# A decoder trunk in fp32 on one core: the identity is multiplied with itself in TensorE's waits at the seams between stages

**Trace summary.** The page is one execution under the profiler, slowest core; times in us unless marked ns, Lnnn a source line. Parts: engine busy times, 40 slices in busy tenths (PEclk is TensorE's granted clock), DMA queues, the critical chain, the costliest instruction groups (busy, mean ns, idle before and its releaser), DMA issues. The chain is left out here.

```text
span 2931.5 us, 45334 instructions
## 1 busy us (share of the span) xinstructions
PE 2790.3 (95%) x17422; PEld 2348.7 (80%) x17422; DVE 1961.5 (67%) x3104; ACT 1240.4 (42%) x2235; POOL 344.1 (12%) x273
## 2 busy tenths in 40 slices
PE   8999988979999999999999989799989999999998
PEld 6888777868888888788878868699968888887886
DVE  6644455665899999636599851355548999996365
ACT  4333255732454444322456732455443444443322
POOL 0000083230000000000000010455401000000000
PEclk9999998989999999999999989899999999999999
DMA  4333262523312221544423431522042122224444
GB/s 175 115 115 115 76 216 54 151 97 133 138 65 87 87 87 72 194 157 147 149 93 109 147 120 44 192 89 89 17 151 110 65 87 87 73 86 180 154 145 146
DMA packets 149933, 337.81 MB, mean 115 GB/s; under 512 B 35889, under 2 KB 69873, under 8 KB 139121
## 3 DMA queue, kind: packets, MB, share of 16 engines
q1 hardware_dynamic: 129056, 316.30, 30.9%
q10 hardware_dynamic: 20688, 18.94, 2.0%
HBM read 250.07 MB, written 85.10 MB: 114 GB/s over the span
## 5 line engine op out<-in xcount | busy, mean ns | idle before, releaser
L1592 DVE TENSOR_TENSOR ffn_a_lo<-ffn_a_raw,ffn_a_hi 128x512 fp32r<-128x512 f32 x76 | 52.5, 691 | 202.3 <-ACT ffn_a_hi L1474 202.3
L1686 POOL TENSOR_TENSOR ffn_down_rstd<-ffn_down_rstd,ffn_down_power 128x1 f32<-128x1 f32 x15 | 16.4, 1096 | 1326.2 <-DVE ffn_down_rstd L1621 1326.2
L1474 ACT CAST ffn_a_hi<-ffn_a_raw 128x512 fp32r<-128x512 f32 x76 | 47.3, 623 | 290.2 <-PE ffn_down_acc L1519 269.8
L745 DVE TENSOR_TENSOR even_in_w_lo<-even_in_raw_left,even_in_w_hi 128x512 fp32r<-128x512 f32 x80 | 49.9, 685 | 88.2 <-ACT even_in_w_hi L670 88.2
L1519 PE MATMUL ffn_down_acc<-two_hi,ffn_a_hi 128*128 128x512 f32 x320 | 99.4, 392 | 3.2 <-DVEq L1586 2.8
L1519 PE MATMUL ffn_down_acc<-four_hi,ffn_a_hi 128*128 128x512 f32 x320 | 98.5, 389 | 3.1 <-DVEq L1586 3.1
L633 PE MATMUL even_in_acc<-even_in_w_hi,even_x_hi 128*128 128x512 f32 x256 | 99.6, 389 | 0.0
L634 PE MATMUL even_in_acc<-even_in_w_lo,even_x_hi 128*128 128x512 f32 x256 | 99.6, 389 | 0.0
L635 PE MATMUL even_in_acc<-even_in_w_hi,even_x_lo 128*128 128x512 f32 x256 | 99.6, 389 | 0.0
L1519 PE MATMUL ffn_down_acc<-two_lo,ffn_a_hi 128*128 128x512 f32 x320 | 99.1, 391 | 0.0
L1519 PE MATMUL ffn_down_acc<-two_hi,ffn_a_lo 128*128 128x512 f32 x320 | 99.0, 391 | 0.0
(11 more groups left out here) (704 smaller groups left out, 8762.9 us busy)
## 6 DMA issues: line engine op xcount, KB each, us to landing
ffn_w_raw<-in_ffn_up SPq DMA_DIRECT2D x42, 1024.0 KB, 4.9
ffn_down_w_raw<-in_ffn_down SPq DMA_DIRECT2D x80, 512.0 KB, 3.8
ffn_a_raw<-hidden SPq DMA_DIRECT2D x84, 256.0 KB, 4.0
hp<-even_in_stage SPq DMA_DIRECT2D x13, 1024.0 KB, 4.4
even_out_w_raw<-in_ev_w_out SPq DMA_DIRECT2D x22, 512.0 KB, 3.9
hidden<-even_mixed SPq DMA_DIRECT2D x22, 512.0 KB, 2.6
ffn_w_raw<-in_od_w_qkv SPq DMA_DIRECT2D x11, 1024.0 KB, 5.8
hidden<-odd_mixed SPq DMA_DIRECT2D x22, 512.0 KB, 2.6
```

The source lines that it names most:

```text
L745: dve.tensor_tensor(w_lo[:, p % 2, k], source(i)[:, k], f32(w_hi[:, p % 2, k]), ALU.subtract).then_inc(lo_ready, 1)
L1474: act.copy(a_hi[:, s], a_part(2 * i + s, s, hf)).then_inc(hi_ready, 1)
L1592: dve.tensor_tensor(a_lo[:, s], a_part(k, s, hf), f32(a_hi[:, s]), ALU.subtract).then_inc(lo_ready, 1)
L1686: pool.tensor_tensor(rstd[:, t], rstd[:, t], power[:], ALU.pow).then_inc(rstd_done, 1)
```

**Timings so far.**

| | before |
|---|---|
| time, median of 3 runs | 2934.87 us (2931.83 to 2936.24) |
| the profiled execution's own time | 2933.28 us |
| its span in the profile | 2931.5 us |
| mean granted clock of TensorE | 0.981 |
| PE busy | 2790.3 us, 95% |
| DVE busy | 1961.5 us, 67% |
| ACT busy | 1240.4 us, 42% |
| POOL busy | 344.1 us, 12% |

**Computes.**

```python
def _even_mixer(x, positions, w_in, w_out):
    hproj = x @ w_in
    ...
    ya = _rms(_retention(qa, ka, _heads(va, RET_HEADS).astype(F32)))
    ...
    yb = _merge(_dilated_attention(qb, kb, _heads(vb, DIL_HEADS))).astype(x.dtype)
    return jnp.concatenate([ya, yb], -1) @ w_out

def _odd_mixer(x, w_in, conv_w, a_log, dt_bias, norm_w, w_out):
    hproj = x @ w_in
    qkv = jax.nn.silu(_causal_dwconv(hproj[..., :3 * GDN_W], conv_w))
    ...
    o = _rms(_gated_delta_rule(q, k, v, beta, g)) * norm_w.astype(F32)
    o = (_merge(o) * jax.nn.silu(gate.astype(F32))).astype(x.dtype)
    return o @ w_out

def _conv_ffn(x, w_up, conv_w, conv_b, w_down):
    hproj = _causal_dwconv(x @ w_up, conv_w) + conv_b
    gate, val = hproj[..., :D_FF], hproj[..., D_FF:]
    return (jax.nn.silu(gate) * val) @ w_down

def reference(x, ...):
    for layer in range(DEPTH):
        ...
        x = _layernorm(DN_ALPHA * x + mix, ln1_g[layer], ln1_b[layer])
        ffn = _conv_ffn(x, ffn_w_up[layer], ffn_conv_w[layer], ffn_conv_b[layer], ffn_w_down[layer])
        x = _layernorm(DN_ALPHA * x + ffn, ln2_g[layer], ln2_b[layer])
    return x
```

**Patch.** A helper issues a fixed number of matmuls of the 128x128 fp32 identity with itself, each of which opens and closes its own accumulation, into a PSUM region that holds nothing needed at that time. It is called in TensorE's program at the stages' starts and ends, in front of or between existing waits. In some places a wait is added ahead of it, for the bank that it writes or so that it begins after a certain step.

```diff
+def keep_busy(pe, to, ident, count):
+    for _ in range(count):
+        pe.matmul(to, ident[:], ident[:], start=True, stop=True)
 # project_tokens (odd_gate), end
+            pe.wait_ge(acc_free, 2 * n_tiles + 1)
+            keep_busy(pe, acc[:, 0, 0, 0:P], ident, 14)
 # project_pairs (even_in), start and end
+            keep_busy(pe, acc[:, 1, 3, 0:P], ident, 40)
+            pe.wait_ge(hi_ready, 1)
+            keep_busy(pe, acc[:, 1, 3, 0:P], ident, 8)
             for h in range(2):
                 for k in range(KD):
                     plain(h, k)
             for g in range(GROUPS):
                 for i in range(ORDER):
                     product(g, i)
+            pe.wait_ge(added, 3 * HALF_T * GROUPS)
+            keep_busy(pe, banks(GROUPS - 1, ORDER - 2)[:, 3, 0:P], ident, 11)
 # ffn_up (both), end
+            pe.wait_ge(c21_done, W - 1)
+            keep_busy(pe, result(W, 0)[:, 0:P], ident, 12)
 # project_out, start; not first: even_out alone
             pe.sem_inc(step_done, 2)
+            if not first:
+                keep_busy(pe, acc[:, HALF_T - 1, 1, 0:P], ident, 48)
+                pe.wait_ge(hi_ready, 2)
+                keep_busy(pe, acc[:, HALF_T - 1, 1, 0:P], ident, 8)
 # project_heads (odd_out), start
+            keep_busy(pe, acc[:, HALF_T - 1, 1, 0:P], ident, 8)
 # retention: first chunk (not prev), and end
             def body(n, s, prev, one, two):
+                if not prev:
+                    keep_busy(pe, t_ps[:, 0], ident, 4)
                 pe.wait_ge(rot_done, 2 + 2 * n + 2)
...
                 mm.then_inc(scores_done, 1)
+                if not prev:
+                    keep_busy(pe, t_ps[:, 2 * H], ident, 14)
                 pe.wait_ge(qk_rot, 2 + 2 * n + 2)
...
             by_chunks(pe, body)
+            pe.wait_ge(dq_copied, TT)
+            keep_busy(pe, t_ps[:, 2 * H], ident, 38)
             output(TT - 1)
+            keep_busy(pe, t_ps[:, 2 * H], ident, 8)
 # dilated: start, and the last two turned tiles
+            keep_busy(pe, pt_ps[:, 0], ident, 16)
             score(0)
+            keep_busy(pe, pt_ps[:, 0], ident, 16)
             score(1)
...
             for t in range(TT):
-                pe.wait_ge(y_done, t + 1)
                 if t == TT - 2:
                     pe.wait_ge(o_copied, 2 * UNITS)
+                if t >= TT - 2:
+                    keep_busy(pe, y_ps[TT - 1][:, 0], ident, 36)
+                pe.wait_ge(y_done, t + 1)
 # conv_tokens (odd_qkv): the first product, and the last two turned tiles
             def product(m, i):
-                pe.wait_ge(lo_done, ORDER * m + i + 1)
+                if m > 0 or i > 0:
+                    pe.wait_ge(lo_done, ORDER * m + i + 1)
                 if m == 0 and i < 6:
                     pe.wait_ge(evicted, (2, 2, 3, 3, 4, 4)[i])
+                if m == 0 and i == 0:
+                    keep_busy(pe, result(0, 0)[:, 0:P], ident, 22)
+                    pe.wait_ge(lo_done, 1)
...
+            pe.wait_ge(u2_done, W)
             for g in range(2):
+                keep_busy(pe, result(W, 0)[:, 0:P], ident, (40, 20)[g])
                 turn_tile(2 * LAST + g)
+            keep_busy(pe, result(W, 0)[:, 0:P], ident, 10)
 # delta_rule (gdn): start and end
+            keep_busy(pe, fours[0][:, 0], ident, 46)
+            pe.wait_ge(gc_in[0], 16)
+            keep_busy(pe, fours[0][:, 0], ident, 24)
             for q in range(2):
                 kk(0, q)
             for q in range(2):
                 qk(0, q)
+            keep_busy(pe, fours[0][:, 0], ident, 22)
             first_x(0)
...
             for q in range(2):
                 outputs(TT - 1, q)
+            keep_busy(pe, fours[0][:, 0], ident, 60)
             turn_out(TT - 1)
+            keep_busy(pe, fours[0][:, 0], ident, 8)
```

More of the change, by code:

```diff
@@ L289, in project_tokens @@
 def project_tokens(nc, name, xhi, xlo, w, n_tiles, out, x_dram=None, beside=None, func=ACT.Copy,
-                   stored=None, first=None, places=None):
+                   stored=None, first=None, places=None, ident=None):
     with ExitStack() as ctx:
@@ L468, in _, with project_pairs @@
                 products(n, False)
-def project_pairs(nc, name, xhi, xlo, w, n_tiles, out, x_dram, beside, stored, chunk, factor, cos, sin):
+            pe.wait_ge(acc_free, 2 * n_tiles + 1)
+            keep_busy(pe, acc[:, 0, 0, 0:P], ident, 14)
+def project_pairs(nc, name, xhi, xlo, w, n_tiles, out, x_dram, beside, stored, chunk, factor, cos, sin, ident):
     KH = KD // 2
@@ L823, in _, with ffn_up @@
             chunk.scale(pool)
-def ffn_up(nc, kept, xhi, xlo, x_raw, w_raw, w, taps_dram, h_dram, h_stored, first, places, following, rows, late=None):
+def ffn_up(nc, kept, xhi, xlo, x_raw, w_raw, w, taps_dram, h_dram, h_stored, first, places, following, rows, ident, late=None):
     KH = KD // 2
@@ L4115, in build @@
                 project_pairs(nc, "even_in", x_hi, x_lo, t["ev_w_in"], EV_IN // NB, hp, t["x_turned"],
-                              lambda sc: rotary_tables(sc, t["positions"], t["inv_freq"], cos, sin), hp_stored, chunk, t["ret_factor"], cos, sin)
+                              lambda sc: rotary_tables(sc, t["positions"], t["inv_freq"], cos, sin), hp_stored, chunk, t["ret_factor"], cos, sin, ident)
             with ExitStack() as shared:
@@ L4137, in build @@
         rest = ffn_up(nc, up, hi, lo, mixed[:, 0:KD], w_raw, t["ffn_up0"], t["ffn_taps0"], hidden, h_stored[0], up_first,
-                      (two, one), down_first, rows, late)
+                      (two, one), down_first, rows, ident, late)
         x_ctx.close()
@@ L4154, in build @@
                                                           t["od_dt_bias"], upper, ident, gates, sumsq, gc_rows),
-                           ACT.Silu, gate_stored, gate_first, (one, two))
+                           ACT.Silu, gate_stored, gate_first, (one, two), ident)
         places_ctx.close()
```

**Effect.** Slower: a run takes 1.1% more time than it did.

| | before | after |
|---|---|---|
| time, median | 2933.35 us | 2966.01 us (2965.57 to 2967.66) |
| ratio, 95% interval | | 1.0113 (1.0101 to 1.0126) |
| span in the profile | 2931.5 us | 2964.3 us |
| mean granted clock of TensorE | 0.981 | 0.997 |
| PE busy | 2790.3 us, 95% | 2896.9 us, 98% |

(The median before is of four runs here; the three shown ahead of the prediction had 2934.87 us.)

What follows compares the result with a forecast made beforehand. TensorE was taken to bound nearly the whole program, with latencies at the seams. From 2935 us, 20 us off for the clock and 2 us added for overruns gave 2917 us, range 2907 to 2929.

Steps and rivals of the forecast that it cites:

- What bounds the kernel, and that the change moves nothing but the clock: Nearly whole program: TensorE bounds it, busy 95% of the span; latencies bind the seams; the change removes no wait.
- The price of a filler: Some 500 small added matmuls: 0.11 to 0.13 us each at full clock, 0.25 at half; 40 fill about 5 us.
- Most counts look shorter than the wait that they stand in: Waits given fillers: most outlast them; overruns start real work perhaps 1 us later in a few places, 2 us in all.
- The worth of the clock: Start and seams: about 59 us busy at low clock, half (29 us) would go, two thirds on the path: 20 us.
- About 111 us of the span pass at 1.2 GHz: Whole span: time at the low clock, taken from the mean granted clock of 0.981; about 111 us.
- The strongest way to the other side: Fillers at 1.2 GHz: 40 take 10 us, long seams end some 2 us later, about 2945 us; slower overall 0.05.

**Why the prediction was wrong.**

I forecast 2917 us, faster; measured were 2966 us, slower by 1.1%. The main cause is the length of the fillers, the products of the identity that `keep_busy` issues. Each call of the fp32 product of the identity with itself is two matmul instructions, 0.22 us at the full clock, and 581 calls are some 130 us, in waits that were mostly shorter than what was put into them. With the counts halved the kernel took 2924.69 us (0.9966 of before); with full counts of a transpose, one instruction a call and so at the price that I had taken, 2925.94 us (0.9965), inside the range that I gave.

- *What bounds the kernel, and that the change moves nothing but the clock.* The first half was right: TensorE sets the time, so that 97% of the filler length added by doubling all counts came out as time. The clock moved as forecast, from a mean of 0.981 to 0.997. But the fillers' own length moved more. From the trace before to the trace after, some stages and gaps between stages grew by 40 us in sum and others shrank by 7.2 us; the difference is the 32.8 us by which the span grew.
- *The price of a filler: "0.11 to 0.13 us each at the full clock", and 40 of them "fill about 5 us". This is the step that failed.* I took the price from a row of eight turned tiles, 1.04 us. Turning a tile is a transpose and one instruction a call; the filler is a plain fp32 product. 36 calls took 8.20 us in the trace after, as 72 instructions: (8.20 - 0.275) / 35.5 = 0.223 us each, where 0.275 us is the length of a single instruction and 35.5 calls are the 71 steps between starts. The trace of before held the right count. In its groups by line, the 64 products of the delta rule's keys with themselves (8 chunks of 8 heads, plain fp32, 128x128) stand as 128 instructions, with 20.2 / 64 = 0.32 us of busy time a product, some of it at the low clock:

```profile
L3569 PE MATMUL gdn_bank<-gdn_x_t 128*128 128x128 f32 x128 | 20.2, 306 | 14.3 <-DMA gdn_x_t<-feat 13.5 <-issue 0.8
```

  The Trainium skill says in "FP8 and Floating Point Precision", section "TensorE Precision Notes", that true FP32 takes four passes through the array, and in "TensorE: Matmul & The Clock Gate", section "Wait — 56ns, not 53.3ns?", that matmuls of 128 columns issued back to back start 55.6 ns apart at the full clock. An estimate from the two pages is 4 x 55.6 = 222 ns for a filler; the trace agrees with 0.223 us.
- *"Most counts look shorter than the wait that they stand in", with 2 us for overruns.* There were 581 calls, not some 500, and I never set the counts beside the waits one by one. In dilated attention alone, two waits of 4.62 and 4.53 us got 8.20 us of fillers each; the first product of the program moved from 13.00 to 17.75 us; the gap before the delta rule grew from 13.49 to 20.17 us. With all counts doubled the kernel took 3091.64 us (a single run), 125.6 us more for 1,162 more instructions. This term hangs on the price: with transposes, at half the length, the time was 2925.94 us.
- *The worth of the clock: half of 59 us of slow busy time, two thirds of it on the path, 20 us.* Too high, by half: with halved counts the median gained 10 us (2934.74 to 2924.69). In the trace of that kernel the stages and gaps that got shorter gained 13.4 us in sum, and others grew by 4.9 us, 4.4 of them in retention and the gap before it, for a reason that stays open. Where TensorE alone sets the pace, the rule of one half held: 5.7 us of slow products at the program's start promised 2.85 us, and the input projection became 2.84 us shorter; the second layer's output projection (`odd_out`) had 4.5 us of slow busy time and became 2.13 us shorter. Where the slow matmuls stand between waits for other engines, less came: the 13.3 us of slow busy time in dilated attention gave 3.2 us, not 6.6. For retention and the delta rule I can't say: their lengths differ by 2 us and more from trace to trace (the delta rule took 292.39 us before, 291.32 with the added waits and no filler at all, 291.80 with halved counts and 294.64 with transposes). And the clock was not at the upper level throughout with halved counts either: the windows view of that trace has 0.57 from 1734 to 1738, from 1840 to 1844 and from 1874 to 1878 us, with TensorE busy.
- *"About 111 us of the span pass at 1.2 GHz", from the mean granted clock.* My sum didn't use it, and it is a poor measure. Part of the 111 us lies behind the last matmul (from 2920.0 to 2931.4 us it is 0.67, and TensorE does nothing), and the slow start isn't in it: the windows view shows 1.00 for the first 19 us, in which the products take 0.63 us.
- *The strongest way to the other side: the fillers run at 1.2 GHz, at double price, "about 2945".* The double price was right, its reason wrong. Apart from the start the clock was high, and every call had two instructions. I gave the price of the main case no such doubt. Even this way undercounted what the price does: it took 2 us for each long seam, where the gap before the delta rule alone grew by 6.7 us, and dilated attention by 5.2 us, and it stopped 21 us short of the measured time.

That the waits added beside the fillers delay work was a rival, and it was excluded: with the waits kept and no filler issued, the kernel took 2936.28 us, 1.0007 of before (0.9997 to 1.0016).

**What to carry to other kernels.**

Work put into a wait is free only up to the wait's end, and on the engine that sets the time all beyond it is paid in full: list each filler's length beside the idle time before the instruction that follows, and leave some of it idle. Take the price of an instruction from a row of the same operation and type, and compare the count of instructions in that row (x72) with the calls in the source (36), since one call may be two instructions. In this kernel a low granted clock was worth half of the busy time under it only in stretches without waits (2.84 us of 2.85 in the input projection); where the engine waited between bursts it gave back less (3.2 us of 6.6 in dilated attention).

**What the runs showed of the hardware.**

- Transposes by TensorE raised the clock and held it. In the kernel with transposes as fillers, only they ran on TensorE before the first two real products, which then took 0.47 and 0.40 us (0.76 and 0.63 at the low clock), and the mean granted clock was 0.996, as with products (0.995). The Trainium skill says in "TensorE: Matmul & The Clock Gate", section "Part 4: PE-mode transpose", that the high clock does not engage for transposes, which don't count as busy in the same way; the measurement decides, and here they count. The trace lists both operations as MATMUL, so whether the page means another form of the instruction isn't shown.
- The clock stayed low through work that came in bursts between waits. Before the change the window from 460 to 480 us, at the end of retention and the start of dilated attention, stood at 0.50 throughout, with TensorE busy for 13.03 of its 20 us. With halved counts, where fillers stand between the bursts, the same window stands at 1.00, in the windows view of that run (us; busy us of PE, PEld, DVE, ACT, POOL with their counts; granted clock; DMA share; GB/s). Dilated attention begins 1.6 us later in that kernel, so the two windows don't hold quite the same work:

```profile
460.00:480.00 20.00, 15.44 (x157) 14.11 (x156) 9.36 (x52) 8.73 (x20) 11.58 (x11) 1.00 0.29 61
```
